# Attention scores as pairs of 64-row matmuls on the two halves of TensorE's rows

### What does this kernel compute?

```python
def sliding_window_attention(q, k, v, sinks):
    # q: (B,S,8,64); k,v: (B,S,2,64); BLOCK = WINDOW = 128
    ...
    kb = jnp.concatenate([kp[:, :-1], kp[:, 1:]], axis=2)  # (B,nb,2*BLOCK,HKV,DH)
    scores = jnp.einsum('bnqgrd,bnkgd->bngrqk', qb, kb).astype(jnp.float32) * ATTN_SCALE
    ...
    scores = jnp.where(valid[None, :, None, None], scores, -jnp.inf)
    m = jnp.maximum(jnp.max(scores, axis=-1, keepdims=True), sink)
    p = jnp.exp(scores - m)
    p = p / (jnp.sum(p, axis=-1, keepdims=True) + jnp.exp(sink - m))
    o = jnp.einsum('bngrqk,bnkgd->bnqgrd', p.astype(v.dtype), vb)
```

### Which lines change?

The two units of a block and a `gi` are issued together: their four matmuls alternate between rows 0 to 63 (first key head) and 64 to 127 (second), each pair writing two different banks. A matmul contracts over 64 partitions, so the keys are kept once and no zeros are written; a tile of keys is copied out of PSUM by one instruction over 128 partitions where there were two over 64. The planner's operation for a score covers the pair, takes both banks, and has the length of two matmuls where it had two for each unit.

```diff
         bank = self.z(s, ld, n)
-        s.op = self.op("act", "kcopy", s, 2 * t_act(n), [s.op, self.pads, m.copy and m.copy.op], [bank])
+        s.op = self.op("act", "kcopy", s, t_act(n), [s.op, m.copy and m.copy.op], [bank])
...
-    def score(self, m, b, gi, ty):
-        s = Step("score", b=b, gi=gi, ty=ty, mix=m)
-        m.unit[b, gi, ty] = s
+    def scores(self, m, b, gi):
         ti = tile_at(m.tiles, b)
-        bank, e, pm, pt, sm = self.mbank.take(s), self.eb.take(s), self.pm.take(s), self.pts.take(s), self.smb.take(s)
-        s.prevs = (bank, sm, e, pm, pt)
+        pair = []
+        for ty in range(2):
+            s = Step("score", b=b, gi=gi, ty=ty, mix=m)
+            m.unit[b, gi, ty] = s
+            s.prevs = (self.mbank.take(s), self.smb.take(s), self.eb.take(s), self.pm.take(s), self.pts.take(s))
+            pair.append(s)
+        pair[0].up, pair[1].up = pair[1], pair[0]
         ks = [m.kc[i].op for i in ({ti, max(ti - 1, 0)})]
-        o = self.op("pe", "score", s, t_mm(256, 2), [m.qc[2 * gi, ti].op, m.qc[2 * gi + 1, ti].op, m.copy and m.copy.op] + ks, [bank])
+        o = self.op("pe", "score", pair[0], t_mm(256, 2), [m.qc[2 * gi, ti].op, m.qc[2 * gi + 1, ti].op, m.copy and m.copy.op] + ks,
+                    [x.prevs[0] for x in pair])
+        for s in pair:
+            s.pe_op = o
+            self.softmax(s, o)
+        return pair
+
+    def softmax(self, s, o):
+        b = s.b
+        bank, sm, e, pm, pt = s.prevs
         o = self.op("dve", "s_hide", s, t_dve(256), [o, self.masks], [bank])
...
             for gi in range(2):
-                units = []
-                for ty in range(2):
-                    units.append(self.score(m, b, gi, ty))
-                    k += 1
-                    if k <= NFRONT:
-                        for _ in range(FILLS):
-                            next(fill, None)
+                units = self.scores(m, b, gi)
+                k += 2
+                if k <= NFRONT:
+                    for _ in range(2 * FILLS):
+                        next(fill, None)
                 late.append((b, gi, units, bank))
...
-        KP = sb("KP", [128, 2, HT + 128], BF16)
+        KP = sb("KP", [128, HT + 128], BF16)
...
-                m_bank(s)
+                pair = (s, s.up)
+                for x in pair:
+                    m_bank(x)
                 q.wait_ge(q_copied, m.qc[2 * s.gi + 1, ti])
                 q.wait_ge(k_copied, m.kc[ti])
                 if m.copy is not None:
                     q.wait_ge(kv_moved, m)
                 for i in range(2):
-                    ins = e.matmul(gb(s)[:, i * 256:(i + 1) * 256], lhsT=QT[:, 2 * s.gi + i, q0:q0 + 128],
-                                   rhs=KP[:, s.ty, k0:k0 + 256], start=True, stop=True)
-                ins.then_inc(score_mm.sem, score_mm.tick(s))
+                    for x in pair:
+                        hs = slice(x.ty * 64, (x.ty + 1) * 64)
+                        ins = e.matmul(gb(x)[:, i * 256:(i + 1) * 256], lhsT=QT[hs, 2 * s.gi + i, q0:q0 + 128],
+                                       rhs=KP[hs, k0:k0 + 256], start=True, stop=True)
+                        if i == 1:
+                            ins.then_inc(score_mm.sem, score_mm.tick(x))
...
-                for hh in range(2):
-                    ins = e.activation(out=KP[hh * 64:(hh + 1) * 64, hh, x0:x0 + n],
-                                       in_=gb(s)[hh * 64:(hh + 1) * 64, 0:n], func=AF.Copy)
-                ins.then_inc(k_copied.sem, k_copied.tick(s))
+                e.activation(out=KP[:, x0:x0 + n], in_=gb(s)[:, 0:n], func=AF.Copy).then_inc(k_copied.sem, k_copied.tick(s))
...
-            def pads():
+            def sinks():
...
-                e.memset(KP[64:128, 0, :], 0.0)
-                e.memset(KP[0:64, 1, :], 0.0).then_inc(pads_set.sem, pads_set.tick(0))
...
-                e.tensor_copy(out=KP[:, 0, 0:128], in_=KP[:, 0, src * 128:(src + 1) * 128])
-                e.tensor_copy(out=KP[:, 1, 0:128], in_=KP[:, 1, src * 128:(src + 1) * 128])
+                e.tensor_copy(out=KP[:, 0:128], in_=KP[:, src * 128:(src + 1) * 128])
```

More of the change, by code:

```diff
@@ L562, in score @@
         s.op = self.op("pool", "mask", s, 2 * t_pool(256), [o, self.masks], [pt], lag=2.5)
-        return s
     def pv(self, m, b, gi, units, bank):
@@ L674, in consts @@
             self.poolc = self.land[3, 1]
-            self.sink = self.pads = self.op("dve", "pads", 0, 3.2, [self.land[0, 0]])
+            self.sink = self.op("dve", "sinks", 0, 0.2, [self.land[0, 0]])
     def schedule(self):
@@ L1010, in build_program @@
         x_gain, r_copied = signal("x_gain"), signal("r_copied")
-        eps_set, ones_set, pads_set, sink_set = signal("eps_set"), signal("ones_set"), signal("pads_set"), signal("sink_set")
+        eps_set, ones_set, sink_set = signal("eps_set"), signal("ones_set"), signal("sink_set")
         glu_done, hid_done, x_added, o_added = signal("glu_done"), signal("hid_done"), signal("x_added"), signal("o_added")
@@ L1335, in kcopy @@
                 q.wait_ge(z_mm, s)
-                q.wait_ge(pads_set, 0)
                 if m.copy is not None:
                     q.wait_ge(kv_moved, m)
-                for hh in range(2):
-                    ins = e.activation(out=KP[hh * 64:(hh + 1) * 64, hh, x0:x0 + n],
-                                       in_=gb(s)[hh * 64:(hh + 1) * 64, 0:n], func=AF.Copy)
-                ins.then_inc(k_copied.sem, k_copied.tick(s))
+                e.activation(out=KP[:, x0:x0 + n], in_=gb(s)[:, 0:n], func=AF.Copy).then_inc(k_copied.sem, k_copied.tick(s))
             def qcopy(s):
@@ L1662, in dve_program @@
                     vnorm(s)
-                elif what == "pads":
-                    pads()
+                elif what == "sinks":
+                    sinks()
                 elif what == "pdiff":
```

### What did one profiled run look like?

How to read it: one execution, slowest core, us unless ns; L and a number is a source line. 1 busy time by engine, 2 the same in 40 slices (tenths; PEclk the granted TensorE clock), 3 DMA queues, 4 the chain that set the end, 5 groups by cost and what they waited for, 6 DMA issues and landing times.

```text
span 2380.5 us, 42396 instructions; the slowest of 8 cores (2373.5 to 2380.5 us)
## 1 busy us (share of the span) xinstructions
PE 2330.0 (98%) x13592; PEld 1282.1 (54%) x13592; DVE 1363.8 (57%) x2747; ACT 767.0 (32%) x1741; POOL 762.5 (32%) x1062
## 2 busy tenths in 40 slices
PE   6999999999999999999999999999999999999997
PEld 3566666555555445566665666554454644544444
DVE  4633365877565885733346233747958478565335
ACT  4311155332145332411123111453324534232113
POOL 2200123663124663300023001325644166432111
PEclk9999999999999999999999999999999999999999
DMA  8544434444434545443434344455444455347443
GB/s 215 90 70 66 66 61 80 69 74 76 66 64 83 87 77 82 73 74 62 70 65 72 63 67 67 72 83 83 74 83 77 69 84 87 63 77 150 77 78 94
DMA packets 111574, 189.71 MB, mean 80 GB/s; under 512 B 44288, under 2 KB 78208, under 8 KB 110720
## 3 DMA queue, kind: packets, MB, share of 16 engines
q0 software_dynamic: 66640, 159.93, 42.4%
q1 hardware_dynamic: 44720, 27.08, 4.5%
HBM read 329.83 MB, written 8.39 MB: 142 GB/s over the span
## 4 chain that ended last, share of the span: by engine, by line
PE 92%; DMA 2%; issue 2%; DVE 1%; POOL 1%; ACT 1%; SPq 0%; DVEq 0%; POOLq 0%; ACTq 0%
PE PS L1099 51%; PE PS L1121 25%; PE PS L1149 5%; PE PS L1221 5%; PE PS L1158 2%; PE PS L1173 1%; DMA s_PTs<-s_Pm 1%; DMA s_X<-xT 1%; PE PS L1187 1%; POOL s_accb L1763 1%; DMA s_FW<-wgu 0%; ACT s_sqb L1303 0%; PE PS L1130 0%; POOL s_accb L1757 0%; PE PS L1199 0%
## 5 line engine op out<-in xcount | busy, mean ns | idle before, releaser
L1099 PE MATMUL PS<-s_H,s_FW 128*128 128x384 bf16 (+1 forms) x7040 | 1327.9, 348 | 3.2 <-DMA s_FW<-wgu 3.2
L1099 PEld LDWEIGHTS PS<-s_H,s_FW 128*128 128x128 bf16 x7040 | 686.4, 98 | 592.1 <-issue 9.8
L1121 PE MATMUL PS<-s_aT,s_FW 128*128 128x384 bf16 (+3 forms) x3600 | 667.3, 343 | 3.6 <-DVE s_X L1496 2.1
L1485 DVE TENSOR_TENSOR s_aT<-s_stm,PS 128x384 bf16<-128x384 f32 (+1 forms) x440 | 266.8, 607 | 502.3 <-PE PS L1099 493.1
L1121 PEld LDWEIGHTS PS<-s_aT,s_FW 128*128 128x128 bf16 x3600 | 347.9, 98 | 292.8 <-issue 11.6
L1496 DVE SCALAR_TENSOR_TENSOR s_X<-PS,s_X 128x384 f32<-128x384 f32 (+3 forms) x656 | 389.5, 598 | 183.9 <-PE PS L1121 181.5
L1284 ACT ACTIVATE s_stm<-PS 128x384 f32<-128x384 f32 (+1 forms) x242 | 123.1, 510 | 705.2 <-PE PS L1099 704.7
L1709 POOL DMA_DIRECT2D s_FW<-wdn x128 | 93.7, 732 | 536.2 <-PE PS L1099 525.1
L1704 POOL DMA_DIRECT2D s_FW<-wgu x176 | 98.9, 562 | 489.7 <-PE PS L1121 296.0
L1303 ACT ACTIVATE s_sqb<-s_X 128x768 bf16<-128x768 f32 (+2 forms) x172 | 132.2, 788 | 245.7 <-DVE s_X L1496 119.0
L1286 ACT ACTIVATE s_stm<-PS 128x512 f32<-128x512 f32 (+1 forms) x198 | 111.1, 561 | 259.4 <-PE PS L1099 249.6
(11 more groups left out here) (81 smaller groups left out, 1349.9 us busy)
## 6 DMA issues: line engine op xcount, KB each, us to landing
s_FW<-wgu POOLq DMA_DIRECT2D x176, 512.0 KB, 5.2
s_FW<-wdn POOLq DMA_DIRECT2D x64, 384.0 KB, 4.7
s_FW<-wdn POOLq DMA_DIRECT2D x64, 320.0 KB, 4.4
s_MW<-win POOLq DMA_DIRECT2D x24, 512.0 KB, 5.2
s_MW<-wout POOLq DMA_DIRECT2D x16, 512.0 KB, 5.6
s_X<-xT SPq DMA_DIRECT2D x5, 1536.0 KB, 16.2
out<-s_X SPq DMA_DIRECT2D x6, 768.0 KB, 3.9
out<-s_X SPq DMA_DIRECT2D x6, 512.0 KB, 3.5
```

Source lines behind the costliest of these rows:

```text
L1099: ins = e.matmul(fb(s)[:, 0:n], lhsT=FW[:, s.load.slot, o + k * 128:o + (k + 1) * 128], rhs=H[:, k, s.a0 * 128:s.a1 * 128], start=k == 0, ...
L1121: ins = e.matmul(fb(s)[:, 0:n], lhsT=FW[:, s.load.slot, w0 + j * 128:w0 + (j + 1) * 128], rhs=aT[:, j, l0:l0 + n], start=j == 0, stop=j == ...
L1485: e.tensor_tensor(out=aT[:, s.j, l0:l0 + n], in0=stm[:, s.slot, 0:n], in1=fb(s)[:, 0:n], op=ALU.mult).then_inc(hid_done.sem, hid_done.tick(s))
```

### How fast was the old version?

| what | value |
|---|---|
| runs | 2385.7, 2388.32, 2846.75 us |
| profiled execution, span of the slowest core | 2380.5 us |
| spans of the eight cores | 2373.5 to 2380.5 us |
| mean granted TensorE clock of the cores | 0.997 to 0.998 |
| TensorE busy | 2330.0 us (98%), 13592 matmuls |
| VectorE, ScalarE, GpSimd busy | 1363.8, 767.0, 762.5 us |
| TensorE idle until ScalarE's squares (L1303) | 25.7 us |
| TensorE idle until masked probabilities (L1843) | 3.8 us |
| TensorE idle until a score bank is free (L1426) | 1.7 us, 3 times |

### What was predicted before the run?

TensorE was taken as the bound, busy 2330.0 of 2380.5 us; a possible 14 us from overlapping halves, mostly eaten by shape changes, left 0 to 6 us won, with waits unsized: 2385 us, range 2370 to 2400.

### Did it help?

Change in run time: +0.31%.

The changed kernel takes 2393.26 us, the median of 14 runs, against 2387.10 us of 14 runs of the kernel before; the ratio is 1.0031, with a 95% interval of 1.0023 to 1.0038. It is slower, by some 6 to 7 us. (All times here are medians of all runs, while a ratio compares only runs without a disturbed die, and with runs of the kernel before that were taken alongside, so a time and its ratio need not agree to the last 0.1%.)

The account below looks back on a forecast made before the run.

Parts of the forecast that it names:

- 0 to 6 us won: Score matmuls on TensorE: expected net gain of the row halves after the cost of changing the array's shape, 0 to 6 us.
- the halves of the rows overlap perfectly: Score pairs on TensorE: if so, 0.22 us falls away in each of 66 pairs, 14 us or 0.6%.
- taking two banks at once, and a changed order: Score pairs taking two of four banks, and the order: may add or remove some us of TensorE waits, no sign.
- a shape-changed group of four: Old products on column halves: four matmuls take 0.43 us, as much as four issued one by one.
- The price of the change of shape: Around a pair on TensorE: some 0.09 us going in and 0.12 us coming out, eating the pairing's 0.21 us.
- The rival named in the prediction: Row halves don't overlap and still pay both boundaries: 0.21 us times 66, 14 us more, 2402 us; no separate chance given.
- The halved key copy: Key copies on ScalarE, 24 pieces of 11.4 us in all before: halved, but off the path.

### Why was the prediction wrong?

The forecast was 2385 us, in a range of 2370 to 2400 us, with 0 to 6 us won. The 2393.26 us lie inside the range, but by the width of the range and not by its reasoning: the direction was wrong, and the kernel became slower, by a ratio of 1.0031 (1.0023 to 1.0038).

**The main cause is one number of the planner.** The change lets a pair of units, four matmuls, be planned with the length of two, 0.22 us, on the view that the halves of the rows overlap perfectly. In the trace a pair between FFN matmuls takes 0.41 us. All engines work in the order that the planner fixes, so 66 pairs told 0.2 us too short make it believe that TensorE has some 13 us to spare in the mixers. With the planned length put back to four matmuls, and nothing else, the changed kernel took 2386.53 us, a ratio of 0.9999 (0.9988 to 1.0011). With only the planned length of the old kernel's units halved, and its matmuls untouched, the old kernel took 2395.96 us, a ratio of 1.0040 (1.0024 to 1.0056). The loss comes and goes with that number, whichever matmuls are used. In step with the error it does not go: a pair planned at three matmuls, 0.33 us and still too short, gave 0.9982. Shown is that the order made with 0.22 us is a bad one; that it is bad because 0.22 us is too short is the likely reading of the rows that follow.

**How the order costs time.** FFN matmuls are the fill that keeps TensorE busy while the other engines work off a norm. Three kernels have the short plan: the changed one, the same with full-row matmuls, and the old one with its planned length halved. In all three 16 gate and up matmuls are left between the first norm's matmul and the down projection behind the first output projection, and TensorE waits 3.40 us for VectorE's hidden activations; in the kernel before, and in the changed kernel with a pair planned at three or four matmuls, 40 are left and it waits 1.47 us. The 24 that are missing are 3.9 us of work, not far from what the planner took to be free in one mixer (16 pairs of 0.2 us, 3.2 us, an estimate from these rows); that it was for this that it moved them is inferred, while the rows show that they are gone. On one core, followed before and after, the waits for VectorE, ScalarE and GpSimd in the six largest groups, without the squares, rose from 10.7 to 18.5 us. On the mean of the six cores with complete traces TensorE's idle time over the whole span rose from 48.1 to 58.4 us, 10.3 us.

**The clock adds to the bill.** During that wait of 3.40 us the granted clock of the followed core fell to 0.50, the 1.2 GHz level, and ten matmuls that take 1.79 us at 2.4 GHz lasted 3.36 us. The wait stands on all eight cores, and on five of them the clock dropped there. Every core of the changed kernel has one to three such drops between 100 and 2330 us, where seven of eight had none; a drop costs 1.7 to 3.4 us of full clock. On the mean of the six cores the clock lost while matmuls were in flight rose from 1.3 to 4.2 us. So waits cost 10.3 us more and the clock 2.9 us more, against 4.9 us that the halves and the other order won in TensorE's work: the span grew by 8.3 us.

**The step that failed.** The prediction said that taking two banks at once, and a changed order, "may add or remove some us of TensorE waits", and gave it no size or sign. Taking two banks at once was not what cost: with it in place and only the planned length put back, the loss was gone. The order that the short length made was, and it was left without a price: 10.3 us of idle time and 2.9 us of clock on the mean of six cores, more than the 0 to 6 us that the forecast put on the side of the win. The prediction had both numbers that were needed: it worked out 0.43 us for a shape-changed group of four from the starts of the old trace, and the diff plans the pair with half of that. It did not put the two side by side. It also left out the clock behind the waits.

**What held.** The price of the change of shape was right, and with it the 0 to 6 us as a win in TensorE's work, which fell by 4.9 us. The products with the values had shown 0.43 us for four matmuls on column halves, with 0.09 us going in and 0.12 us coming out; the scores on row halves take 0.41 us, with 0.09 us and about 0.10 us. The Trainium skill says in "TensorEngine Tiling (Array Packing)", section "Key Properties", that changing the tiling mode drains TensorE; the trace agrees, with these gaps at either side of a pair. The section "Theoretical Speedup" of that page has up to 2x for a half-sized contraction; here, in pairs between full-sized matmuls, 0.44 us became 0.41 us. The rival named in the prediction, halves that do not overlap and still pay both boundaries for 2402 us, was not what happened: four halves that ran one by one would take some 0.43 us without the boundaries, more than the 0.41 us with them. The halved key copy was off the path, as forecast.

**What the halves are worth.** In the order of the changed kernel, full rows instead of halves gave 2400.18 us, a ratio of 1.0055 (1.0037 to 1.0073), and halves 1.0031 (1.0023 to 1.0038), with intervals that just overlap. In the order with four matmuls planned, full rows gave 1.0002 and halves 0.9999, no difference beyond the intervals. TensorE's work at full clock tells them apart in both orders: 2327.1 against 2323.1 us, and 2327.7 against 2322.6 us. So the halves save 4 to 5 us of TensorE's work, and in the second order 2.9 us of that came back as idle time. The starts agree (medians on one core): a pair between FFN matmuls takes 0.42 us against 0.44 us, while 0.11 to 0.12 us are saved where one neighbour is a product on column halves and 0.22 us where both are, since there a boundary is paid in any case.

**What stays open.** With a pair planned at three matmuls the kernel is the fastest of all, with 0.9982 (0.9972 to 0.9992): the same work as with four, 2322.5 us, and 48.1 us idle against 52.0. Why that order waits less is not explained, and with one bad order among four planned lengths, chance is not ruled out for how bad it was.

### What carries over to other kernels?

Where a planner fixes the order from modelled lengths, a change has two effects: what the instruction costs, and what the plan now believes; the modelled length belongs beside the length in the trace before anything else is judged, and an error on the short side may spend the fill that a later wait needs, as at 0.22 us here (at 0.33 us it did not). Matmuls on half the array win little one pair at a time: between full-sized matmuls a pair won 0.02 to 0.03 us of 0.44, and 0.1 to 0.2 us beside matmuls of yet another shape; a long run of them was not measured. A win in an engine's work shows in the time only as far as it does not come back as waits, so read the two apart. On an engine that is 98% busy, price a new wait with the clock drop that may follow it.

### What did the runs show of the hardware that was not expected?

A VectorE instruction on 128x2 elements, usually about 0.16 us, can last almost 3 us while GpSimd works without a pause. On core 6 of the changed kernel such a subtraction (VectorE's timeline) held back the exponential, whose bank the next pair of scores waited for:

```profile
828.72 2.95 DVE L1615 TENSOR_TENSOR s_smb<-s_smb,s_nsink 128x2 f32<-128x2 f32 x2
```

Two instructions stand in that row, and the first of them lasts 2.88 us, to 831.60. GpSimd's timeline has five instructions back to back over it, the last ending at 831.58:

```profile
828.41 0.68 POOL L1849 TENSOR_TENSOR s_PTs<-s_PTs,s_masks 128x256 bf16<-128x256 bf16 x1
829.04 0.67 POOL L1850 TENSOR_TENSOR s_PTs<-s_PTs,s_masks 128x256 bf16<-128x256 bf16 x1
829.67 0.66 POOL L1849 TENSOR_TENSOR s_PTs<-s_PTs,s_masks 128x256 bf16<-128x256 bf16 x1
830.29 0.66 POOL L1850 TENSOR_TENSOR s_PTs<-s_PTs,s_masks 128x256 bf16<-128x256 bf16 x1
830.92 0.66 POOL L1859 TENSOR_TENSOR s_H<-s_tgb,s_GUT 128x256 bf16<-128x256 f32 x1
```

Over the 132 instructions of that line the durations run from 144 to 2883 ns with a median of 156. In the kernel before, the minimum of the same size reaches 2771 ns on the slowest core and 3698 ns on another, so the effect is not new, and the scores' wait for a bank rose only from 1.7 to 2.2 us on core 5. The Trainium skill, "SBUF — State Buffer", section "SBUF: two separate sides", calls the port pair of the two engines an exclusive lock that is held for a whole instruction, the other engine being blocked. The trace agrees that VectorE stood still, and it shows the block lasting through five instructions of GpSimd, not one. It is not so every time: of the eleven such instructions of the softmax that lasted over 1 us on core 6, eight ended 0.02 to 0.03 us after such a stretch of GpSimd and three within one, and 17 of the usual length lie wholly inside one.
